# Turning two more hidden chunks of each feed-forward stage on VectorE, with the seams between stages written in another order

**Profiler page.** The page is one execution under the profiler, slowest core; times in us unless marked ns, Lnnn a source line. Parts: engine busy times, 40 slices in busy tenths (PEclk is TensorE's granted clock), DMA queues, the critical chain, the costliest instruction groups (busy, mean ns, idle before and its releaser), DMA issues.

```text
span 1890.1 us, 24908 instructions
## 1 busy us (share of the span) xinstructions
PE 1883.7 (100%) x9038; PEld 1578.3 (84%) x9038; DVE 1499.4 (79%) x2832; ACT 1100.2 (58%) x1828; POOL 153.0 (8%) x193
## 2 busy tenths in 40 slices
PE   9999999999999999999999999999999999999999
PEld 7888998888888898888888888888888888888887
DVE  6996787986798768898679867679867986857985
ACT  6555876555655586555655556555555555655553
POOL 1110030000000013000000014100000000500000
PEclk9999999999999999999999999999999999999999
DMA  7765535664566553666466645355655664535663
GB/s 249 241 220 180 191 132 180 218 202 160 197 229 211 171 187 122 201 204 202 160 203 215 206 141 186 113 179 201 201 170 177 217 208 145 181 115 182 204 201 109
DMA packets 97786, 350.25 MB, mean 185 GB/s; under 512 B 10880, under 2 KB 12032, under 8 KB 97408
## 3 DMA queue, kind: packets, MB, share of 16 engines
q1 hardware_dynamic: 95184, 340.13, 53.8%
q10 hardware_dynamic: 2448, 8.53, 1.2%
q0 software_dynamic: 32, 0.00, 0.0%
HBM read 347.57 MB, written 1.05 MB: 184 GB/s over the span
## 4 chain that ended last, share of the span: by engine, by line
PE 61%; DVE 2%; ACT 1%; issue 0%; DMA 0%; POOL 0%; POOLq 0%; DVEq 0%; ACTq 0%
PE ps_gu L492 12%; PE ps_gu L494 12%; PE ps_gu L493 12%; PE ps_acc L492 6%; PE ps_acc L494 6%; PE ps_acc L493 6%; DVE sb_wl L2061 1%; PE ps_gu L797 1%; PE ps_acc L512 1%; PE ps_gu L798 1%; PE ps_gu L799 1%; PE ps_gu L1164 0%; PE ps_acc L1125 0%; PE ps_tr L539 0%; PE ps_acc L1178 0%
## 5 line engine op out<-in xcount | busy, mean ns | idle before, releaser
L492 PE MATMUL ps_gu<-sb_wh,sb_xh 128*128 128x512 f32 (+2 forms) x1592 | 624.5, 392 | 0.0
L494 PE MATMUL ps_gu<-sb_wh,sb_xl 128*128 128x512 f32 (+2 forms) x1592 | 617.9, 388 | 0.0
L493 PE MATMUL ps_gu<-sb_wl,sb_xh 128*128 128x512 f32 (+2 forms) x1592 | 617.0, 388 | 0.0
L1365 ACT ACTIVATE sb_wh<-sb_raw,sb_const 128x512 fp32r<-128x512 f32 x346 | 249.0, 720 | 260.6 <-DMA sb_raw<-stream 148.9
L2061 DVE TENSOR_TENSOR sb_wl<-sb_raw,sb_wh 128x1024 fp32r<-128x1024 f32 (+2 forms) x294 | 350.3, 1221 | 41.5 <-ACT sb_wh L1369 39.0
L494 PEld LDWEIGHTS ps_gu<-sb_wh,sb_xl 128*128 128x128 f32 x1592 | 298.8, 188 | 60.9
L1369 ACT ACTIVATE sb_wh<-sb_raw 128x1024 fp32r<-128x1024 f32 (+2 forms) x294 | 300.8, 1042 | 81.4 <-PE ps_acc L494 42.7
L492 PEld LDWEIGHTS ps_gu<-sb_wh,sb_xh 128*128 128x128 f32 x1592 | 299.0, 188 | 58.8 <-issue 0.8
L493 PEld LDWEIGHTS ps_gu<-sb_wl,sb_xh 128*128 128x128 f32 x1592 | 299.2, 188 | 57.4
L2056 DVE SCALAR_TENSOR_TENSOR sb_wl<-sb_raw,sb_const,sb_wh 128x512 fp32r<-128x512 f32 x346 | 259.5, 750 | 107.0 <-ACT sb_wh L1366 105.8
L2123 DVE STREAM_TRANSPOSE sb_scratch<-sb_scratch 32x128 f32<-32x128 f32 x1024 | 310.2, 303 | 20.2 <-DVE sb_scratch L2114 0.5
(11 more groups left out here) (281 smaller groups left out, 1570.7 us busy)
## 6 DMA issues: line engine op xcount, KB each, us to landing
sb_raw<-stream SPq DMA_DIRECT2D x620, 512.0 KB, 4.3
...
sb_scratch<-stream SPq DMA_DIRECT2D x6, 512.0 KB, 8.6
sb_gpost<-post_gains ACTq DMA_DIRECT2D x6, 512.0 KB, 5.3
...
sb_scratch<-gain_rows ACTq DMA_DIRECT2D x4, 512.0 KB, 6.4
...
```

The source lines that it names most:

```text
L492: pe.matmul(out, xh, wh, start=start, stop=False)
L493: pe.matmul(out, xh, wl, start=False, stop=False)
L494: return pe.matmul(out, xl, wh, start=False, stop=stop)
L1365: go(m.wh[:, u % RING, 0:512], m.unit(u)[:, 0:512], ACT.Copy, scale=m.gpre[:, e, k:k + 1])
```

**Timings so far.**

- device time, median of 3 runs: 1891.96 us (1891.42 to 1892.94)
- the profiled execution: 1891.43 us
- its span, first to last instruction: 1890.1 us
- granted TensorE clock: 1.000
- busy: TensorE matmul, TensorE weight load: 1883.7 us (100%), 1578.3 us (84%)
- busy: VectorE, ScalarE, GpSimd: 1499.4 us (79%), 1100.2 us (58%), 153.0 us (8%)
- HBM: 184 GB/s over the span

**Task.**

```python
def swiglu(x, w_gu, w_down):
    g, u = jnp.split(x @ w_gu, 2, axis=-1)
    return (jax.nn.silu(g) * u) @ w_down

# first block
f = swiglu(rms_norm(x, ffn1_pre_g[l]), ffn1_w_gu[l], ffn1_w_down[l])
x = x + 0.5 * rms_norm(f, ffn1_post_g[l])
m = hybrid_mixer(rms_norm(x, mix_pre_g[l]), ...)
x = x + rms_norm(m, mix_post_g[l])
f = swiglu(rms_norm(x, ffn2_pre_g[l]), ffn2_w_gu[l], ffn2_w_down[l])
x = x + 0.5 * rms_norm(f, ffn2_post_g[l])

# second block
x = x + 0.5 * swiglu_ffn(rms_norm_2(x, ffn1_norm[l]), ...)
```

**Modification.**

`turn_squares`, `both_high` and `both_low` now do chunks 0 to 9; only chunk 10 is turned by TensorE (`turn_last`, with `last_high` and `last_low` in place of `hidden_high` and `hidden_low`). The down units of chunks 0 and 9 move four places back in the stream, behind the next chunk's gate and up units. `steady` has one form for all its chunks. Each seam begins with a new helper, `last_of_first`, which does gate and up of chunk 10 for block A and one unit of it for block B, then the last two down products of block A, then the other three units of block B; the down products of block B come behind. The queues of ScalarE and VectorE at the seams are written to match.

```diff
 def gate_up_unit(e, j, q):
 
-    return FIRST_UNIT[e] + 6 * j + q - (2 if 1 < j < LAST else 0)
+    return FIRST_UNIT[e] + 6 * j + q - (2 if j else 0)
 
 
 def down_unit(e, j, i):
 
-    return FIRST_UNIT[e] + 6 * j + 4 + i + (4 if 0 < j < LAST - 1 else 0)
+    return FIRST_UNIT[e] + 6 * j + 4 + i + (4 if j < LAST else 0)
...
-    def turn_hidden(f, j, t):
-        pe.wait_ge(*s.hid_done[t].at(11 * f + j + 1))
+    def turn_last(f, t):
...
     def down(f, j, t, half):
 
         place = hidden_place(j, t)
-        if squared(j):
+        if j < LAST:
             pe.wait_ge(*s.both_low.at(squared_count(f, j)))
         else:
...
+    def units(f, j, t, lo, hi):
+        for q in range(lo, hi):
+            gate_up(f, j, t, q)
 
     def steady(f):
-        gate_up(f, 1, 0, 0)
-        gate_up(f, 1, 0, 1)
-        turn_hidden(f, 0, 1)
-        gate_up(f, 1, 0, 2)
-        gate_up(f, 1, 0, 3)
-        down(f, 0, 1, 0)
-        down(f, 0, 1, 1)
-        for q in range(4):
-            gate_up(f, 1, 1, q)
-        for j in range(2, LAST - 1):
+        for j in range(1, LAST):
             for t in range(2):
-                for q in range(4):
-                    gate_up(f, j, t, q)
+                units(f, j, t, 0, 4)
             for t in range(2):
                 down(f, j - 1, t, 0)
                 down(f, j - 1, t, 1)
-        for q in range(4):
-            gate_up(f, LAST - 1, 0, q)
-        gate_up(f, LAST - 1, 1, 0)
-        gate_up(f, LAST - 1, 1, 1)
-        turn_hidden(f, LAST - 1, 0)
-        gate_up(f, LAST - 1, 1, 2)
-        gate_up(f, LAST - 1, 1, 3)
-        for t in range(2):
-            down(f, LAST - 2, t, 0)
-            down(f, LAST - 2, t, 1)
+
+    def last_of_first(f):
+
+        units(f, LAST, 0, 0, 4)
+        units(f, LAST, 1, 0, 1)
         down(f, LAST - 1, 0, 0)
+        turn_last(f, 0)
         down(f, LAST - 1, 0, 1)
-
-    def post(f, e):
-
-        gate_up(f, LAST, 0, 0)
-        gate_up(f, LAST, 0, 1)
-        gate_up(f, LAST, 0, 2)
-        turn_hidden(f, LAST - 1, 1)
-        gate_up(f, LAST, 0, 3)
-        down(f, LAST - 1, 1, 0)
-        turn_hidden(f, LAST, 0)
-        down(f, LAST - 1, 1, 1)
-        gate_up(f, LAST, 1, 0)
         down(f, LAST, 0, 0)
         down(f, LAST, 0, 1)
-        gate_up(f, LAST, 1, 1)
-        gate_up(f, LAST, 1, 2)
-        gate_up(f, LAST, 1, 3)
+        units(f, LAST, 1, 1, 4)
+
```

TensorE's queue at the seams into mix1 and into mix2 (behind a mixer, block B's gate and up now follow block A's with no turn and no down product between):

```diff
         pe.wait_ge(s.const_loaded, 16)
-        turn_hidden(f, LAST - 1, 1)
-        gate_up(f, LAST, 0, 0)
-        gate_up(f, LAST, 0, 1)
-        gate_up(f, LAST, 0, 2)
-        gate_up(f, LAST, 0, 3)
+        last_of_first(f)
         down(f, LAST - 1, 1, 0)
-        turn_hidden(f, LAST, 0)
         down(f, LAST - 1, 1, 1)
-        down(f, LAST, 0, 0)
-        down(f, LAST, 0, 1)
-        gate_up(f, LAST, 1, 0)
-        gate_up(f, LAST, 1, 1)
-        gate_up(f, LAST, 1, 2)
-        gate_up(f, LAST, 1, 3)
+        turn_last(f, 1)
         turn_x(e, 0, 0)
         turn_x(e, 0, 1)
         turn_x(e, 0, 2)
-        turn_hidden(f, LAST, 1)
-        zdt_part(0, 0)
         down(f, LAST, 1, 0)
...
 
-        gate_up(f, LAST, 0, 0)
-        turn_hidden(f, LAST - 1, 1)
-        gate_up(f, LAST, 0, 1)
+        last_of_first(f)
         down(f, LAST - 1, 1, 0)
+        turn_last(f, 1)
         down(f, LAST - 1, 1, 1)
-        gate_up(f, LAST, 0, 2)
-        gate_up(f, LAST, 1, 0)
-        gate_up(f, LAST, 0, 3)
-        gate_up(f, LAST, 1, 1)
-        turn_hidden(f, LAST, 0)
-        gate_up(f, LAST, 1, 2)
-        gate_up(f, LAST, 1, 3)
-        down(f, LAST, 0, 0)
-        turn_hidden(f, LAST, 1)
-        down(f, LAST, 0, 1)
         down(f, LAST, 1, 0)
+        turn_x(e, 0, 0)
         down(f, LAST, 1, 1)
```

ScalarE's queue at the seams into mix1 and mix2:

```diff
         x_squares(e, 0, 0)
         x_squares(e, 0, 1)
-        split(1)
         silu(f, LAST, 1)
+        split(1)
+        last_high(f, 1)
+        split(1)
         x_high(e, 0, 0)
         x_high(e, 0, 1)
-        hidden_high(f, LAST, 1)
-        split(1)
-        split(1)
         x_high(e, 0, 2)
         post_squares(e, 1, 0)
         split(1)
         post_squares(e, 1, 1)
+        split(1)
         x_squares(e, 1, 0)
         x_squares(e, 1, 1)
+        split(1)
         split(1)
         x_high(e, 1, 0)
         silu_z(0)
...
+        last_high(f, 0)
+        split(1)
+        split(1)
+        x_squares(e, 0, 0)
         silu(f, LAST, 1)
         table(EXP)
-        hidden_high(f, LAST, 1)
-        split(1)
-        x_squares(e, 0, 0)
         x_squares(e, 0, 1)
+        split(1)
+        last_high(f, 1)
         split(1)
         x_squares(e, 1, 0)
         x_high(e, 0, 0)
         x_high(e, 0, 1)
         x_high(e, 0, 2)
         x_squares(e, 1, 1)
```

VectorE's queue in a stage and at the same two seams:

```diff
     def steady(f):
+        turn_squares(f, 0)
         for j in range(1, LAST):
             split(1)
-            if squared(j - 1):
-                both_low(f, j - 1)
-            else:
-                hidden_low(f, j - 1, 1)
+            both_low(f, j - 1)
             split(1)
             hidden(f, j, 0)
-            split(1)
-            if not squared(j):
-                hidden_low(f, j, 0)
-            split(1)
+            split(2)
             hidden(f, j, 1)
-            if squared(j):
-                turn_squares(f, j)
+            turn_squares(f, j)
...
-        hidden(f, LAST, 1)
+        last_low(f, 1)
         x_low(e, 0, 0)
         x_low(e, 0, 1)
-        hidden_low(f, LAST, 1)
-        split(1)
-        split(1)
         split(1)
         x_low(e, 0, 2)
+        split(1)
+        split(1)
         post_scale(e, 1, 0)
         post_mean(e, 1)
         post_scale(e, 1, 1)
+        split(1)
         post_add(e, 1, 0)
...
         split(1)
-        hidden_low(f, LAST - 1, 1)
-        split(1)
-        split(1)
+        both_low(f, LAST - 1)
         split(1)
         hidden(f, LAST, 0)
-        hidden_low(f, LAST, 0)
+        last_low(f, 0)
+        split(1)
+        gains()
+        update(e, 0, 0)
+        update(e, 0, 1)
         split(1)
         hidden(f, LAST, 1)
-        split(1)
-        update(e, 0, 0)
-        hidden_low(f, LAST, 1)
-        update(e, 0, 1)
         x_mean(e, 0)
-        update(e, 1, 0)
+        last_low(f, 1)
         normed(e, 0, 0)
         normed(e, 0, 1)
         normed(e, 0, 2)
+        split(1)
+        split(1)
+        update(e, 1, 0)
         x_low(e, 0, 0)
```

More of the change, by code:

```diff
@@ L1524, in plain @@
         split(1)
-        split(1)
-        hidden_high(f, LAST - 1, 1)
+        both_high(f, LAST - 1)
         split(1)
         silu(f, LAST, 0)
+        last_high(f, 0)
         split(1)
-        hidden_high(f, LAST, 0)
-        split(1)
-        silu(f, LAST, 1)
-        hidden_high(f, LAST, 1)
         split(1)
         x_squares(e, 0, 0)
+        silu(f, LAST, 1)
+        x_squares(e, 0, 1)
+        last_high(f, 1)
         x_high(e, 0, 0)
-        x_squares(e, 0, 1)
+        split(1)
+        x_high(e, 0, 1)
+        split(1)
+        split(1)
         split(1)
@@ L1916, in mix2 @@
         split(1)
+        both_high(f, LAST - 1)
         split(1)
-        hidden_high(f, LAST - 1, 1)
+        silu(f, LAST, 0)
+        last_high(f, 0)
         split(1)
         split(1)
-        split(1)
-        silu(f, LAST, 0)
-        hidden_high(f, LAST, 0)
-        split(1)
+        x_squares(e, 0, 0)
         silu(f, LAST, 1)
         table(EXP)
-        hidden_high(f, LAST, 1)
+        x_squares(e, 0, 1)
         split(1)
-        x_squares(e, 0, 0)
-        x_squares(e, 0, 1)
+        last_high(f, 1)
         split(1)
@@ L2227, in post @@
         split(1)
-        hidden_low(f + 1, 0, 0)
-        split(1)
         split(1)
@@ L2236, in plain @@
         split(1)
-        hidden_low(f, LAST - 1, 1)
+        both_low(f, LAST - 1)
+        split(1)
         hidden(f, LAST, 0)
+        last_low(f, 0)
+        split(1)
+        update(e, 0, 0)
+        update(e, 0, 1)
+        split(1)
+        hidden(f, LAST, 1)
+        last_low(f, 1)
+        x_low(e, 0, 0)
+        x_mean(e, 0)
+        split(1)
+        x_low(e, 0, 1)
         split(1)
         split(1)
-        hidden_low(f, LAST, 0)
+        update(e, 1, 0)
+        update(e, 1, 1)
         split(1)
-        split(1)
-        hidden(f, LAST, 1)
-        update(e, 0, 0)
-        hidden_low(f, LAST, 1)
-        update(e, 0, 1)
-        split(1)
-        update(e, 1, 0)
-        x_low(e, 0, 0)
-        update(e, 1, 1)
-        x_mean(e, 0)
+        x_low(e, 1, 0)
         x_mean(e, 1)
-        x_low(e, 1, 0)
-        split(1)
         x_low(e, 1, 1)
-        x_low(e, 0, 1)
-        split(1)
         hidden(f + 1, 0, 0)
-        split(1)
-        hidden_low(f + 1, 0, 0)
         split(1)
@@ L2444, in mix1 @@
         normed(e, 0, 2)
-        hidden(f, LAST, 1)
+        last_low(f, 1)
         x_low(e, 0, 0)
         x_low(e, 0, 1)
-        hidden_low(f, LAST, 1)
+        split(1)
+        x_low(e, 0, 2)
         split(1)
         split(1)
-        split(1)
-        x_low(e, 0, 2)
         post_scale(e, 1, 0)
```

175 lines of the change are left out of this document (52 added, 123 removed).

**Effect.** The edit cost 0.59% of the run time.

The changed kernel takes **1902.8 us** (median of 4 runs, 1901.81 to 1905.18) against 1891.8 us for the kernel before (median of 4): a ratio of 1.0059, with a 95% interval of 1.0042 to 1.0076. It is slower by 11 us, where 1902 was forecast. The profiled execution took 1902.17 us, 10.7 more than the one of before, with a span of 1900.9 us and a mean granted clock of 0.998.

A forecast was written before the change was run, and what follows sets the result against it. TensorE's queue was taken as the bound: 7.6 us of transposes and 2.6 of old waits go, 20.2 of new waits come, +10.0 on 1891.43, so 1902 us. Its own range was 1896 to 1909, the wider one 1884 to 1908.

The forecast's parts named there:

- New waits: At the rewritten seams and the start, TensorE finds operands not yet written: 20.2 us more in all.
- into mix1, third `vu_part`: Seam into mix1: this product waits for its unit's low half, split behind block B's x_squares; 2.6 us, twice.
- post, `x_low`: Post seam: unit 2 of the next gate waits for its input, silu and a split standing ahead of x_high; 1.0 us, twice.
- What went: Chunks 0 and 9 of eight stages lose 32 pairs of TensorE transposes, 0.24 us each by starts: 7.6 us gained.
- The old waits: Seam waits of TensorE in the kernel before, listed as 0.9 and 0.4, taken double by starts: 2.6 us gained.
- VectorE at nothing inside the stages: 76 us more VectorE work costs nothing inside a stage, covered by the chunk's margin of 0.9 us.
- No new waits: Rival: engines run ahead at the seams, TensorE only loses 32 pairs and old waits; 1881 to 1885, chance 0.20 (none or few).
- half the waits: Rival: the 1 us waits vanish, the long ones in mix1 and mix2 are halved; 1891 to 1892, chance 0.14.
- VectorE as the bound: Rival: VectorE's lag isn't regained, both_low is late in chunk after chunk; above 1915, chance 0.04.
- the duration as the price of a transpose: Rival: transposes removed from TensorE cost their durations, 17.5 us gained instead of 7.6, giving 1892; chance 0.03.
- The deciding point named for the first rival: Seam into mix1: whether block B's x_squares starts before TensorE is at the second vu_part; no size given.
- The clock alone: Rival raised after the result, not in the prediction: the clock of 0.998 makes the time, the gaps nothing; no chance given.

The follow-up runs named there:

- e3: Changed kernel with 64 more pairs of transposes on TensorE that nobody reads, in chunks 3 to 6 of each stage: 1922.32 us.
- e4: Changed kernel with some of each turn's 16 VectorE transposes done twice, into unread scratch: 2 more per turn 1905.18 us, 8 more 1989.08 us.
- e6: Changed kernel with the seams into mix1 and mix2 and three small places (behind mix1, post seam, plain seam) all reordered: 1885.61 us, 0.9965 of before.
- e5: Changed kernel with instructions reordered on ScalarE and VectorE behind mix1, in the post seam and in the plain seam: 1896.61 us, 1.0021 of before.
- e2: Changed kernel with the seam into mix2 reordered: last_high behind the table load, x_high ahead of block B's squares, VectorE's update ahead of two splits: 1898.53 us.

**Why the prediction was right.**

*The bound* was read right: only TensorE's queue counts, and the order at a seam decides. *New waits*, forecast and measured (from the starts of TensorE in the changed kernel's profile):

| place | forecast, us | measured, us |
|---|---|---|
| into mix1, third `vu_part`, twice | 2.6 each | 2.78, 2.75 |
| into mix1 and post, `last_low`, four times | 0.2 each | 0.22 each |
| into mix2, `last_low`, twice | 1.2 each | 1.32 each |
| into mix2, `lat_part`, twice | 1.6 each | 1.63, 1.64 |
| behind mix1, `both_low`, twice | 1.5 each | 1.94, 1.42 |
| post, `x_low`, twice | 1.0 each | 0.91 each |
| post, `turn_x(1,0)`, twice | 0.3 each | none seen |
| plain | 1.4 and 0.2 | 1.48 |
| the start | 1.4 | 1.41 |
| sum | 20.2 | 20.4 |

The largest of them in the seam into mix2, on three engines, which answer to the earlier trace rows:

```profile
1119.56 0.39 PE L482 MATMUL ps_acc<-sb_wh,sb_fr 128*128 128x512 f32 x1
...
1120.62 0.42 DVE L2015 TENSOR_TENSOR sb_fr<-ps_tr,sb_fr 128x256 fp32r<-128x256 f32 x1 [0.84 <-ACT sb_fr L1300]
...
1121.10 0.50 PE L480 MATMUL ps_acc<-sb_wh,sb_fr 128*128 128x512 f32 x1 [1.16 <-DVE sb_fr L2015]
...
1125.00 0.63 ACT L1283 ACTIVATE sb_scratch<-sb_x 128x512 f32<-128x512 f32 x1 [3.63 <-DVE sb_x L1969]
...
1126.51 0.46 PE L480 MATMUL ps_gu<-sb_wh,sb_xh 128*128 128x416 f32 x1 [1.47 <-DVE sb_xl L1990]
```

ScalarE stands 3.63 us in front of an `x_squares` while `x_high`, whose input has long been turned, is queued behind it.

*What went*: 32 pairs, priced at 0.24, cost 0.255 (e3): 8.2 us instead of 7.6, since the products behind a pair start a little later for a while, which two starts don't show. The old waits are gone; 2.6 was taken for them, twice what the list has, after one gap. More of `turn_x` is late there than that gap:

```profile
187.81 0.44 PE L512 MATMUL ps_acc<-sb_const,sb_scratch 128*128 128x128 f32 x2
...
189.36 0.38 PE L539 MATMUL ps_tr<-sb_const,sb_scratch 128*128 128x128 f32 x2
```

These eight transposes take 1.55 us, in the changed kernel 0.87 (188.96 to 190.05, less the wait of 0.22). Over all the seams 3 to 4 us went in this way, an estimate from such starts. *VectorE at nothing inside the stages* held (e4 with 2 more, e6).

20.4 - 8.2 less 3 to 4 is 8.2 to 9.2, and the execution took 10.7 more. Two things that no term had make up most of the difference: the clock, 1.5 us, and the start, where x landed later and the first chunk began some 0.5 us later (15.56 instead of 15.03). Both vary from one execution to the next. So the mechanism was right, but that the sum comes within 1 us of the measured time is luck: what went was taken 1 to 2 us too small, and what came without a term was about as much.

Two smaller points. In the post seam the wait had the forecast length, and its deciding cause was another one than the one named (e5). And the forecast's own range ends at 1909, the wider one at 1908; the measured time lies well within both.

*The rivals.* "No new waits" and "half the waits" fall by the list of waits, VectorE as the bound by e6, and the duration as the price of a transpose by e3. The deciding point named for the first rival, `x_squares` ahead of the second `vu_part`, was the right place: they start at 197.98, half a us after TensorE began that product's unit (197.48), and the split of the third one's unit stands behind them. VectorE as the bound has the further answer of e4: 0.6 us more per chunk pass without a new wait. The clock alone falls by e2 and e5: the clock still falls behind both mix1 gaps there, and they are 4.3 and 6.2 us faster.
